# First input tile in column halves, value products between the tiles, last pairs scaled on VectorE, final gain by a broadcast transfer

### What is the reference?

```python
hn = rms_norm(h_res, norm_mix_gain)          # h_res: 16 meta tokens + 512 tokens, 1024 wide
q, k, v, fg, glu_in, gates = split(hn @ w_in)
a = forgetting_attention(q, k, v, fg) @ w_attn_out
u = glu_in[..., :D] * sigmoid(glu_in[..., D:])
c = silu(layer_norm(causal_depthwise_conv(u))) @ w_conv_out + b_conv_out
h_res = h_res + (sigmoid(ga) * a + sigmoid(gc) * c) @ w_out
hn = rms_norm(h_res, norm_mlp_gain)
h_res = h_res + square(relu(hn @ w_mlp_up)) @ w_mlp_down
y = rms_norm(h_res, final_norm_gain)[:, 16:]
```

### Which lines change?

The first input tile is squared in two column halves at once, one on ScalarE and one on VectorE; the second sum, with the epsilon in it, is the bias of the root. It is scaled and transposed in halves. All four full tiles are split in halves. TensorE multiplies tile one by the first value piece ahead of the second tile's transposes, and the second value piece is loaded right behind the second tile. The identity is loaded behind the first tile. For pairs 4 to 7 VectorE scales the probabilities. The final gain is loaded by a transfer that broadcasts it to the partitions; the product that spread it and the copy behind it are gone.

```diff
             sp.dma_start(gain_row[:, :], gain_mix.unsqueeze(0)).then_inc(gain_in, 16)
-            sp.dma_start(ident[:, :], consts[:, 0:P]).then_inc(ident_in, 16)
             for i in range(1, X_TILES):
                 sp.dma_start(x_tile(i), x_all[(i - 1) * P:i * P, :]).then_inc(x_in[i], 16)
                 if i == 1:
-                    load(0)
-            load(1)
+                    sp.dma_start(ident[:, :], consts[:, 0:P]).then_inc(ident_in, 16)
+                if i <= 2:
+                    load(i - 1)
...
# ScalarE, root(nth)
+                cols, bias = slice(0, D), eps_rms[0:n, :]
+                if nth == 0:
+                    cols, bias = slice(0, CHUNK), first_rest
...
-            def high_x(nth):
+            def high_x(nth, half):
+                act.wait_ge(x_turned, halves_to(nth, half))
+                keys_, cols = positions(X_ORDER[nth])
+                ks = slice(half * PER_CHUNK, (half + 1) * PER_CHUNK)
+                A(hn_hi[:, ks, keys_], x_banks(X_ORDER[nth])[:, ks, cols], ACT.Copy).then_inc(x_hi, 1)
...
             root(0)
             hi_until(1)
+            high_x(0, 0)
             root(1)
-            high_x(0)
+            hi_until(2)
+            high_x(0, 1)
+            high_x(1, 0)
             root(2)
-            high_x(1)
-            hi_until(2)
+            high_x(1, 1)
             root(3)
...
             for p in range(4, PAIRS):
                 exponential(p)
-                normalise(p)
...
+            act.wait_ge(mixed, 2)
+            for f in range(2):
+                nc.scalar.dma_start(g_fin[f * OWN:(f + 1) * OWN, :],
+                                    gain_final[f * CHUNK:(f + 1) * CHUNK].unsqueeze(0).broadcast_to([OWN, CHUNK])).then_inc(gain_late_in, 16)
...
-                if n == 1:
-                    act.wait_ge(g_spread, 1)
-                    A(g_fin[:, :], ps[:, GAIN_BANK, :], ACT.Copy, scale=-1.0).then_inc(g_ready, 1)
...
# VectorE
+            def scale_rows(p):
+                dve.wait_ge(inverted, p + 1)
+                V.tensor_scalar(probs[:, 0:T], probs[:, 0:T], rinv[:, p:p + 1], None, ALU.mult).then_inc(normed, 1)
...
-            scale_x(0)
+            V.tensor_tensor_reduce(junk[:, CHUNK:], x_tile(X_ORDER[0])[:, CHUNK:], x_tile(X_ORDER[0])[:, CHUNK:], 1.0 / D, RMS_EPS,
+                                   ALU.mult, ALU.add, first_rest).then_inc(rest_squared, 1)
+            invert_std(0)
+            scale_x(0, slice(0, CHUNK))
+            scale_x(0, slice(CHUNK, D))
             lo_until(1)
+            low_x(0, 0)
+            invert_std(1)
             scale_x(1)
-            low_x(0)
+            lo_until(2)
+            low_x(0, 1)
+            low_x(1, 0)
+            invert_std(2)
             scale_x(2)
...
                 invert(p)
+                scale_rows(p)
...
# TensorE
             turn_x(0)
-            turn_x(1)
             pe.wait_ge(gain_copied, 1)
             value_tile(0, 0, 0)
-            turn_x(2)
-            value_tile(0, 0, 1)
-            value_tile(0, 1, 0)
-            value_tile(0, 1, 1)
-            turn_x(3)
-            value_tile(0, 0, 2)
-            value_tile(0, 1, 2)
-            turn_x(4)
-            value_tile(0, 0, 3)
-            value_tile(0, 1, 3)
+            for t in range(NKT - 1):
+                turn_x(t + 1)
+                value_tile(0, 1, t)
+                if t < NKT - 2:
+                    value_tile(0, 0, t + 1)
...
-                    pe.wait_ge(gain_late_in, 16)
-                    mm(ps[:, GAIN_BANK, :], indicator, g_rows[:, :], start=True, stop=True).then_inc(g_spread, 1)
```

More of the change, by code:

```diff
@@ L56 @@
 V_BANK = 2
+OWN_TURNED, ALL_SPLIT = 2 * NKT, 2 * (NKT - 1) + 1
 HALF = T // 2
@@ L207, in former_product @@
     return max((j for j in range(i) if PRODUCT_AT[j] == PRODUCT_AT[i]), default=-1)
-AO_BANKS, WO_BANKS, UP_BANKS, DOWN_BANKS, SUM_BANK, GAIN_BANK, H_BANKS = (2, 3), (4, 7), (0, 2), (4, 3), 6, 7, (1, 5)
+AO_BANKS, WO_BANKS, UP_BANKS, DOWN_BANKS, SUM_BANK, H_BANKS = (2, 3), (4, 7), (0, 2), (4, 3), 6, (1, 5)
 def build(nc, x_all, x_own, consts, prm_in, b_forget, w_f, weights, gain_mix, gain_final, out):
@@ L268, in build @@
         sel_r = sb("sel_r", [P, 2, P], F32R)
-        with same_room() as mlp:
-            g_rows = mlp("g_rows", [2, CHUNK])
         dec = sb("dec", [P, T], F32R)
@@ L294, in build @@
         head_rows = cst[:, C_SEL - C_MASK:C_SEL - C_MASK + H]
-        indicator = cst[0:2, 0:P]
         halves = cst[:, P:2 * P]
@@ L308, in build @@
         eps_rms, eps_ln, ones = (small[:, 48 + i:49 + i] for i in range(3))
-        bf = small[0:H, 51:52]
+        bf, first_rest = small[0:H, 51:52], small[:, 60:61]
         t_ss, t_r = small[:, 52:56], small[:, 56:60]
@@ L343, in rows_of, with halves_to @@
             return XO + TAIL if i == OWN_TILE else P
+        def halves_to(nth, half):
+            return 2 * nth + half + 1
         def x_tile(i):
@@ L401, in build @@
             sem(n) for n in ("const_set", "q_zero", "probs_zero", "v_zero", "mean_set"))
+        rest_squared = sem("first_tile_rest_squared")
         gain_spread, gain_copied, own_kept = sem("gain_spread"), sem("gain_copied"), sem("own_kept")
@@ L423, in build @@
         u_copied, u_turned, u_relu, u_squared = (sem(n) for n in ("up_copied", "up_turned", "up_relu", "up_squared"))
-        g_spread, g_ready = sem("final_gain_spread"), sem("final_gain_ready")
         y_ready, y_gained, y_squared, y_summed, y_step, y_std = (
@@ L482, in _ @@
             nc.gpsimd.memset(dec[:, :].bitcast(F32), 0.0).then_inc(const_set, 1)
-            pool.wait_ge(x_turned, X_TILES)
+            pool.wait_ge(x_turned, OWN_TURNED)
             nc.gpsimd.memset(q_sb[:, :, :], 0.0).then_inc(q_zero, 1)
@@ L522, in _ @@
                                     ident[:, OWN:].unsqueeze(1).broadcast_to([P, 2, OWN]), ALU.add).then_inc(late_set, 1)
-            nc.gpsimd.tensor_copy(indicator.rearrange("p (h n) -> p h n", n=OWN),
-                                  head_rows[0:2, 0:2].unsqueeze(2).broadcast_to([2, 2, OWN])).then_inc(late_set, 1)
             pool.wait_ge(y_ready, 1)
-            pool.wait_ge(g_ready, 1)
+            pool.wait_ge(gain_late_in, 32)
             nc.gpsimd.tensor_tensor(scratch[:, 0:AT], h_rows[:, 0:AT], g_fin[:, 0:AT], ALU.mult).then_inc(y_gained, 1)
@@ L549, in root, with high_own @@
                 act.wait_ge(x_in[i], 16)
-                if nth:
+                cols, bias = slice(0, D), eps_rms[0:n, :]
+                if nth == 0:
+                    cols, bias = slice(0, CHUNK), first_rest
+                else:
                     act.wait_ge(x_squared, nth)
-                A(junk[0:n, :], x_tile(i), ACT.Square, accum_out=ss[0:n, i:i + 1]).then_inc(x_squared, 1)
+                    act.wait_ge(rest_squared, 1)
+                A(junk[0:n, cols], x_tile(i)[:, cols], ACT.Square, accum_out=ss[0:n, i:i + 1]).then_inc(x_squared, 1)
                 act.wait_ge(x_squared, nth + 1)
-                A(sd[0:n, i:i + 1], ss[0:n, i:i + 1], ACT.Sqrt, bias=eps_rms[0:n, :], scale=1.0 / D).then_inc(x_std, 1)
-            def high_x(nth):
[L557 to L562, removed]
+                if nth == 0:
+                    act.wait_ge(rest_squared, 1)
+                A(sd[0:n, i:i + 1], ss[0:n, i:i + 1], ACT.Sqrt, bias=bias, scale=1.0 / D).then_inc(x_std, 1)
+            def high_x(nth, half):
[3 more added lines that the diff above has]
+                A(hn_hi[:, ks, keys_], x_banks(X_ORDER[nth])[:, ks, cols], ACT.Copy).then_inc(x_hi, 1)
+            def high_own():
+                act.wait_ge(x_turned, OWN_TURNED)
+                keys_, cols = positions(OWN_TILE)
+                A(xs[:, :, :], x_banks(OWN_TILE)[:, :, 0:XO + TAIL], ACT.Copy).then_inc(own_kept, 1)
+                A(hn_hi[:, :, keys_], x_banks(OWN_TILE)[:, :, cols], ACT.Copy).then_inc(x_hi, 1)
             def copy_rows(chunk, used, scale=1.0):
@@ L622, in _ @@
             hi_until(1)
+            high_x(0, 0)
             root(1)
-            high_x(0)
+            hi_until(2)
+            high_x(0, 1)
+            high_x(1, 0)
             root(2)
-            high_x(1)
-            hi_until(2)
+            high_x(1, 1)
             root(3)
-            high_x(2)
+            high_x(2, 0)
+            high_x(2, 1)
             root(4)
-            high_x(3)
-            high_x(4)
+            high_x(3, 0)
+            high_x(3, 1)
+            high_own()
             act.wait_ge(wf_in, 16)
@@ L698, in _ @@
                     copy_rows(CO, last_of(CO), 0.5)
-                if p == 7:
-                    nc.scalar.dma_start(g_rows[:, :], gain_final.rearrange("(f c) -> f c", f=2)).then_inc(gain_late_in, 16)
             act.wait_ge(pv_done, PAIRS)
@@ L756, in lo_until, with invert_std @@
                 emitted[0] = max(emitted[0], end)
-            def scale_x(nth):
+            def invert_std(nth):
                 i = X_ORDER[nth]
@@ L763, in scale_x, with low_x, low_own @@
```

(75 more changed lines are left out.)

### What did one profiled run look like?

One profiled execution on the slowest core, in us unless ns is written; L12 is line 12 of the kernel. 1 busy time (PEld: TensorE's weight loads), 2 busy tenths in 40 slices (PEclk: granted clock), 3 DMA queues, 4 the chain that ended last, 5 costly groups with the idle time before them and its releaser, 6 DMA issues.

```text
span 278.7 us, 4316 instructions; the slowest of 8 cores (275.8 to 278.7 us)
## 1 busy us (share of the span) xinstructions
PE 262.7 (94%) x1796; PEld 169.7 (61%) x1796; DVE 95.3 (34%) x153; ACT 83.0 (30%) x130; POOL 60.4 (22%) x57
## 2 busy tenths in 40 slices
PE   5289999999998999999999999999999999999992
PEld 1278638522498999943488738997654345363661
DVE  1496040303087766557645530311232001000002
ACT  2584131203236535522136320445311010010301
POOL 1000200000049699999800000000000000000001
PEclk9999999999999999999999999999999999999997
DMA  5999999999999997149998459969999999999921
GB/s 116 312 320 333 348 318 346 317 323 342 336 341 334 327 316 245 32 149 322 319 354 336 156 137 328 346 186 328 295 327 346 343 332 347 312 319 339 346 89 39
DMA packets 22386, 79.44 MB, mean 285 GB/s; under 512 B 2542, under 2 KB 2926, under 8 KB 22367
## 3 DMA queue, kind: packets, MB, share of 16 engines
q1 hardware_dynamic: 22123, 78.77, 86.3%
q10 hardware_dynamic: 244, 0.40, 0.4%
HBM read 78.90 MB, written 0.26 MB: 284 GB/s over the span
## 4 chain that ended last, share of the span: by engine, by line
PE 85%; DVE 5%; ACT 4%; DMA 3%; issue 1%; SPq 1%; DVEq 0%
PE ps L1078 20%; PE ps L1192 15%; PE ps L1041 15%; PE ps L1142 10%; PE ps L1122 5%; PE ps L1098 4%; DMA x_rows<-x_all 3%; PE ps L1127 3%; PE ps L1212 3%; PE ps L1227 2%; PE ps L1012 2%; PE ps L1236 1%; PE ps L1061 1%; PE ps L1167 1%; PE ps L1155 1%
## 5 line engine op out<-in xcount | busy, mean ns | idle before, releaser
L505 POOL TENSOR_TENSOR early<-u,prm 128x496 f32<-128x496 f32 x24 | 40.1, 1699 | 41.2 <-DVE u L857 38.7
L755 DVE TENSOR_TENSOR w_lo<-raw,w_hi 128x1024 fp32r<-128x1024 f32 x14 | 18.8, 1351 | 26.4 <-ACT w_hi L543 18.0
L1192 PE MATMUL ps<-hn_hi,w_hi 128*128 128x264 f32 x128 | 26.8, 291 | 0.7 <-ACT k_sb L597 0.7
L1041 PE MATMUL ps<-w_hi,hn_hi 128*128 128x512 f32 x64 | 26.7, 417 | 0.4 <-DVE w_lo L755 0.4
L1078 PE MATMUL ps<-raw,h_own 128*64 128x512 f32 x96 | 26.7, 595 | 0.0
L1192 PE MATMUL ps<-hn_hi,w_lo 128*128 128x264 f32 x128 | 26.1, 286 | 0.0
L1192 PE MATMUL ps<-hn_lo,w_hi 128*128 128x264 f32 x128 | 26.1, 285 | 0.0
L1041 PE MATMUL ps<-w_hi,hn_lo 128*128 128x512 f32 x64 | 25.7, 402 | 0.0
L543 ACT ACTIVATE w_hi<-raw 128x1024 fp32r<-128x1024 f32 x16 | 16.8, 1050 | 18.8 <-DMA raw<-weights 17.1
L1078 PE MATMUL ps<-raw,xs 128*64 128x512 f32 x96 | 21.9, 597 | 0.0
L1192 PEld LDWEIGHTS ps<-hn_hi,w_hi 128*128 128x128 f32 x128 | 20.0, 188 | 2.1 <-ACT k_sb L597 0.9
(11 more groups left out here) (189 smaller groups left out, 380.4 us busy)
## 6 DMA issues: line engine op xcount, KB each, us to landing
raw<-weights SPq DMA_DIRECT2D x119, 512.0 KB, 17.7
raw_extra<-weights SPq DMA_DIRECT2D x14, 512.0 KB, 12.0
x_rows<-x_all SPq DMA_DIRECT2D x4, 512.0 KB, 10.4
raw_hi<-weights SPq DMA_DIRECT2D x3, 512.0 KB, 14.2
raw_conv<-weights SPq DMA_DIRECT2D x2, 512.0 KB, 11.7
raw_own<-weights SPq DMA_DIRECT2D x2, 512.0 KB, 11.1
raw_third<-weights SPq DMA_DIRECT2D x2, 512.0 KB, 15.5
raw_q<-weights SPq DMA_DIRECT2D x1, 512.0 KB, 15.5
```

What stands on the lines that cost most here:

```text
L505: nc.gpsimd.tensor_tensor(products[PRODUCT_AT[i]], windows, taps, ALU.mult).then_inc(conv_mult, 1)
L755: V.tensor_tensor(lo_of(s), raw_of(s), hi_of(s).bitcast(F32), ALU.subtract).then_inc(split_lo, 1)
L1041: last = mm(ps[:, V_BANK + t, :], a[:, k, rows], b, start=k == 0 and j == 0, stop=k == KT - 1 and j == 2)
L1192: last = mm(k_ps[:, half], w, a[:, k, half], start=k == 0 and j == 0, stop=k == KT - 1 and j == 2)
```

### How fast was the old version?

| What | Value |
|---|---|
| Time, median of 3 runs | 279.92 us |
| Profiled execution | 280.51 us, span 278.7 us |
| Spans of the 8 cores | 275.8 to 278.7 us |
| TensorE busy | 262.7 us (94%) |
| VectorE, ScalarE busy | 95.3 us (34%), 83.0 us (30%) |
| Chain that ended last | PE 85%, DVE 5%, ACT 4%, DMA 3% |
| Read from memory | 78.90 MB |

### What was predicted before the run?

The prediction took TensorE to bound the kernel: 1.9 us from the start, 0.4 us from the last pairs and 1.0 us from the final gain sum to 3.3 us, from 279.92 to 276.6 us, range 275.2 to 278.6 us.

### What happened to the run time?

Faster: a run takes 0.59% less time than it did.

The changed kernel takes 278.36 us (median of 10 runs) beside 280.08 us for the kernel before: a ratio of 0.9941, 95% interval 0.9925 to 0.9957. That is 1.7 us less, where 3.3 us were forecast. The profiled execution took 277.68 us with a span of 275.9 us, and it is the quickest of the ten; the spans of its cores run from 274.4 to 275.9 us.

The account below looks back on a forecast made before the run.

Parts of the forecast that it names:

- TensorE's work late in the kernel: After the start: shorter scaling of the last pairs gives at most 0.4 us, the removed final-gain product 1.0 us.
- the scaling of the last pairs on VectorE: Last pairs: TensorE waits only 0.4 us in all for scaled probabilities; shorter scaling on VectorE gives at most that.
- the gain's product: Near the end: the final gain's 1.05 us product on TensorE's path at 235.86 us disappears, giving 1.0 us.
- is small and has much of the end to land: End of kernel: the broadcast transfer of the final gain is small with ample time to land; no cost was deducted.
- should move forward: Weight transfers wait for buffers that TensorE frees, so they should come earlier along with TensorE; no separate size given.
- The start, 1.9 us: Kernel start: first value product ahead of the second tile's transposes, with its chain in halves, gains 1.9 us.
- the tile's chain: First tile: half the 1.06 us square, read, root, reciprocal, half the scaling, half the transposes; first halves split near 13 us.
- The bound given for the start, 2.4 us: Start: fourth value piece is split at 36.28 us, on landing, so the stream can't move forward by much more than 2.4 us.

Follow-up runs that it names:

- the new start alone: Kernel before with only the new start: first-tile halves, value product first, changed loads; pairs scaled on ScalarE, final gain by product: 278.97 us beside 280.17 us, ratio 0.9952.

### Why was the prediction right about TensorE's work and wrong by half?

The change makes the kernel 1.7 us faster (278.36 us beside 280.08 us), because TensorE, which bounds it, starts its unbroken stream about 1.3 us earlier on the slowest core and has 1.5 us less to do or wait for after that. It is not 3.3 us, as foreseen, for two reasons. The broadcast of the final gain, counted as free, makes the last weight pieces land later, just where TensorE has become earlier, and the waits for them take about 0.7 us back. And the start was sized by one unusually late core (1.9 us foreseen, 1.3 us measured).

- **TensorE's work late in the kernel: right.** The forecast took 0.4 us for the scaling of the last pairs on VectorE and 1.0 us for the gain's product. From the first value tail to the last half's sum, a core without waits for weights went from 241.16 to 239.65 us, 1.5 us.
- **The final gain's transfer "is small and has much of the end to land", and so costs nothing: wrong, and the first cause of the shortfall.** From 195 to 262 us the 16 DMA engines are full before and after (329 GB/s on core 3). The broadcast of the gain adds 0.26 MB per core to this stream, by estimate 0.8 us at that rate. The DMA engines' busy share from 262 to 266 us, in the mean of the cores, tells when the stream ends; it rose from 0.58 to 0.72 with the whole change, and was 0.48 with the whole change but the old gain; with the new gain alone it was 0.78. So the product's 1.05 us on TensorE was traded for about as much transfer time, at the place where TensorE had just become early. With half of each of the last eight weight pieces left out (the lighter end) the changed kernel took 277.59 us (ratio 0.9917 where the whole change has 0.9941, the intervals overlapping), and the kernel before, with the same left out, took 279.90 us, unchanged. With the old gain put back into the changed kernel it took 278.75 us: taking the product away is worth about 0.4 us there, not the 1.0 us foreseen. On the kernel before, the new gain alone is worth 0.6 to 0.7 us (279.24 us beside 279.82 us). The Trainium skill says, in "DMA: Bandwidth & Descriptors", section "Issuing engines are not separate DMA queues", that transfers begun by different engines run on the same 16 DMA engines and interleave; the trace agrees, since the gain's transfer goes through ScalarE's queue and the weights of SyncE's queue ended later. The Trainium skill's "HBM Reference", section "Specifications (TRN2)", gives about 358 GB/s per core when both cores of a pair stream; the 329 GB/s over the 67 us here are under that.
- **The weight transfers "should move forward" with TensorE: right for the start, wrong for the whole change.** With the new start alone the stream of weights ended about 0.6 us earlier (mean share 0.42 from 262 to 266 us), and the first value tails came 0.7 us earlier in the mean of the cores. With the whole change it ended about 0.6 us later than before (0.72), because of the broadcast.
- **The start, 1.9 us: the mechanism was right, the size wrong.** The value product ahead of the second tile's transposes started at 12.74 us on core 3 (13 us foreseen), and that core's products for the values of the last 16 positions (the first value tail) came 1.91 us earlier. That 12.74 us lies so near was partly luck: the forecast left the first tile's landing at 8.73 us and let both halves be squared at once. The tile was there at 5.38 us, and the root started at 8.73 us all the same, because VectorE was not free. The size was wrong because the profile's page shows the slowest core of one execution. Before the change the eight cores began the tails of the first value products, with which TensorE's unbroken stream begins, between 29.07 and 31.90 us, roughly in the order in which their first two tiles landed; the profiled one was the latest. After it they lie between 28.95 and 29.99 us. With the new start alone the kernel took 278.97 us beside 280.17 us, ratio 0.9952 (0.9933 to 0.9971): 1.3 us; the mean span of all cores fell by 0.6 us.
- **Halves on two engines: the tile's chain was costed as if VectorE were free.** VectorE copies the spread gain until 7.90 us; its half of the square stood behind that copy though the tile had landed at 5.38 us. With the whole square on ScalarE, and the lighter end, the scaling began 0.2 us behind the copy and the kernel took 277.14 us (ratio 0.9884, 0.9857 to 0.9912), beside 277.59 us (0.9917, 0.9896 to 0.9938) with the halves: not slower, and by the mean span of all cores 0.65 us quicker. Between the traces of these two, the first value tails came 0.33 us earlier in the mean of the cores, and the stretch from the issue of the output's transfers to the end was 0.25 us shorter, for a reason that was not tried. So what the start gained did not come from the halves of the square. Which of the order of the products, the earlier tile and the other halves gave it was not run apart.
- **The bound given for the start, 2.4 us from the landing of the fourth value piece, was no bound:** the landing moved too. On core 3 that piece was split, as it landed, at 33.90 us after the change and at 36.28 us before.
- The sum: 1.3 us from the start and 1.5 us behind it, less 0.7 us of waits for weights, is 2.1 us; measured are 1.7 us. Of the rest, about 0.25 us lies behind the last half's sum, and there behind the issue of the output's transfers (3.13 us from there to the end of the span before, 3.37 us after, in the mean of the cores); what caused that was not tried.

### What carries over to other kernels?

Where the DMA engines are full for the last quarter of a kernel, as here, count a transfer there at their rate, also when another engine starts it: set the time it takes from the stream against the time it saves on the engine that bounds the kernel, and look at how far ahead of its use the last piece lands. On several cores, size a gain at the start from the start times of all cores: the profile of the slowest one showed 1.9 us here, where the time fell by 1.3 us. Before half of an operation is given to another engine, look at what stands ahead of it in that engine's order.

### What did the runs show that was not expected?

With the identity's 64 KB loaded behind the first tile, and nothing else between the gain's row and the tile, ScalarE's first square started at 4.52 to 5.42 us on the eight cores, and at 6.09 to 8.73 us before: 3.35 us earlier on core 3, by moving a transfer of an eighth of the tile's size, and with less spread. Over the traces of all runs it is 4.49 to 6.36 us with the new order (40 cores) and 5.75 to 8.73 us with the old one (24 cores). This move was not run by itself.

Now and then a single core loses about 1 us in the middle, in old and new kernels alike: in the kernel before with half of each of the last eight weight pieces left out, core 6 needed 242.09 us from first tail to last sum where the others needed 241.15, with the old gain in the changed kernel core 1 needed 241.65 us beside 240.7, and in the changed kernel with the first tile squared whole on ScalarE and the lighter end core 3 needed 240.88 us beside 239.65. In all three, the chain of waits goes through GpSimd's tap products and VectorE's sums there, in place of a part of TensorE's key products. What decides between the two was not tried.
